# Scores of two attention heads: from 64 contraction rows each to 128 rows with the other head's queries zero

## The chip, the cores and the metric

The kernel runs on the 8 cores of one Trainium2 chip. Each core has TensorE (PE; its weight loads are shown as PEld), VectorE (DVE), ScalarE (ACT), GpSimd (POOL) and SyncE (SP), which run their own instruction lists in order and meet only at semaphores. The metric is the device time of the slowest core, in microseconds. The cores hold the same program; each has half a sequence of 8192 positions (4096 rows of x, after a halo of 2048 rows) and 16 of the 128 decode rows. They don't exchange data.

## What is computed

One layer: a normalised x goes through one wide projection, from which come the queries, keys and values of four attention groups and the gates.

```python
h = rms_norm(x, norm_gain)
parts = split(h @ w_in)                       # q, k, v of groups 1..3, of B; z_A, z_B, g_A, g_B
# mixer A: 8 heads of 64, groups (window, dilation) = (128, 1), (512, 4), (2048, 16)
#   query t reads t - j*d, j = 0..128; scores q.k/8 - slope*distance; q and k RMS-normalised per head
#   the three groups of a head are added, weighted by their softmax denominators
# mixer B: 8 query heads on 2 key/value heads, window 128, with a sink in the denominator
a = o_a * silu(z_A);  b = o_b * silu(z_B)
y = x + (sigmoid(g_A) * (a @ w_branch_a) + sigmoid(g_B) * (b @ w_branch_b)) @ w_out
```

The decode rows do the same against caches of 128, 512 and 2048 positions, and the shifted caches are written out, which is most of the DMA traffic. Only the prompt's attention is touched here.

## The kernel before

**Layout.** Features lie on the 128 partitions, positions along the row, in bf16. A chunk c of 128 features is a pair of heads: head h = 0 on partitions 0 to 63 (`H0`), head h = 1 on 64 to 127 (`H1`). Mixer A runs chunk by chunk (c = 0..3), in each over two superblocks of 2048 positions with four windows of 512; mixer B runs window by window with its four chunks inside. A projection unit (`norm_unit`, `v_unit`, `silu_unit`) is eight accumulating matmuls of 512 columns, or 32 of 128 for values, in one of three PSUM banks.

**A query on its way.** PE projects it (L1106). ACT squares it (L1322), PE sums the squares over each head with a block matrix (L1117), ACT takes Ln and Exp (L1346, L1348), and DVE multiplies the projection by gain and inverse norm (L1495). For group 1 and B that result goes straight into one of six tiles `QR`. Groups 2 and 3 read positions with a step of 4 or 16: their result goes to `SQ`, and POOL copies it in order of residues (L1752) into a `QR` tile or into `q3T`, which holds 2048 positions. These 64 copies and the 64 straight ones are the only writers of queries.

**A tile.** `band_tiles` (groups 1 and B) and `dil_tiles` (groups 2 and 3) cut a window into tiles of 512 score columns of one head: two tiles for each head and window and group, 512 in all. A tile's scores are three matmuls (128, 256 and 128 columns, bands) or four of 128, with keys as weights and queries moving (L1144). Both operands are cut to the 64 rows of the head. ACT takes Exp (L1363), DVE multiplies by the mask that holds the slopes (L1535), and PE multiplies the values (L1164) with all 128 rows, which are key positions. A window's last tile is followed by `fin`: DVE adds group 3's part (L1542) or copies (L1548), ACT inverts the denominators (L1375 to L1389), POOL applies the gate (L1759 to L1770), SP stores.

**What sets the order.** `make_order` writes one list at build time, and each engine's program walks it. After every projection unit it lets score tiles go at a rate that grows with the number that are ready; a tile's value matmuls follow its scores by `LAG` = 3 tiles; the block sum L1117 comes six matmuls into the next unit. So PE alternates between projection runs, score tiles and value tiles. Weight loads are DMAs from POOL's queue (L1722), cache copies are DMAs from ACT's queue (L1391), loads of x and stores of finished windows are on SP. The decode rows are prepared in pieces in stage B (L1574 copies rows that DMAs then write to the caches).

**Memory.** Region `RA` (32 KB a partition) holds the transposed halo `xTh` first, then `O3`, `q3T`, `QR`, `SZ`, `AS`, and in the last stage `WOUT` and four cache tiles `CT`.

The lines that cut the operands:

```python
rows = H0 if u.h == 0 else H1
for ks, kap, qap, c0, w in u.s:
    ins = pe.matmul(PS[3 + u.st][:, c0:c0 + w], lhsT=kap[rows, :], rhs=qap[rows, :], start=True, stop=True)
```

## Time and profile before

| | us |
|---|---|
| median of 3 runs | 2282.02 (2273.93 to 2332.05) |
| the profiled execution | 2275.69 |
| its span on the slowest core (core 5) | 2274.1 |
| spans of the eight cores | 2248.9 to 2274.1 |
| PE busy (matmuls) | 1896.1 (83%) |
| PEld busy | 1075.4 (47%) |
| DVE busy | 1248.9 (55%) |
| ACT busy | 1221.5 (54%) |
| POOL busy | 424.6 (19%) |
| mean granted TensorE clock, core 5 | 0.919 |

The profile is of one execution, on its slowest core. Busy times of an engine overlap with those of others. A matmul's duration has the array's latency in it, so "PE busy" says more than the array's work; how far apart matmuls start, which the chain of waits shows, is what they cost when they follow each other. The chain goes back from the last instruction, at each step to what released it. "issue" is time in which an engine waited for nothing that the profile shows. A granted clock of 1.00 is 2.4 GHz, 0.50 is 1.2 GHz; between them is a mixture in time. In names of tiles, ra, rb, rc and rd are the shared regions: ra holds queries, `O3` and gates, rc holds group 3's keys and values, rd those of groups 1, 2 and B.

### The profile page before, as it was taken

What the parts mean: (1) busy time and instruction counts of PE and PEld (TensorE: products, weight loads), DVE (VectorE), ACT (ScalarE), POOL (GpSimd) and SP (SyncE); (2) the same over time, 40 slices, a digit from 0 to 9 for tenths busy, and PEclk for the clock granted to TensorE, in tenths of its full rate; (3) what the DMA queues carried; (4) which work ended last, traced back from release to release, by engine and by line L of the source; (5) the groups of instructions that cost most, each with busy time, mean ns of one, the idle gap of its engine ahead of it and who ended that gap; (6) DMA issues with size and microseconds to landing.
All of it is one profiled execution on the core that took longest, in us unless ns stands there. A gap on an engine that the chain in (4) does not pass through costs nothing.

```text
span 2274.1 us, 44235 instructions; the slowest of 8 cores (2248.9 to 2274.1 us)
## 1 busy us (share of the span) xinstructions
PE 1896.1 (83%) x14352; PEld 1075.4 (47%) x14352; DVE 1248.9 (55%) x1948; ACT 1221.5 (54%) x2190; POOL 424.6 (19%) x513
## 2 busy tenths in 40 slices
PE   3677776988889888899788887775877999999996
PEld 1454544555546555565355554342433445444442
DVE  3544455455455454545445545674674667766763
ACT  3544565676666666667466666784887211111110
POOL 0132101212122121121211211331222111111111
PEclk8798888999999889999799988998997999999998
DMA  7498644589646794479954696899464588777665
GB/s 174 136 224 219 158 139 135 159 185 194 178 149 163 163 206 142 149 165 188 179 142 156 157 185 136 156 172 173 119 164 117 174 207 232 196 211 200 179 192 146
DMA packets 133134, 387.66 MB, mean 170 GB/s; under 512 B 15392, under 2 KB 87600, under 8 KB 128656
## 3 DMA queue, kind: packets, MB, share of 16 engines
q10 hardware_dynamic: 5680, 178.06, 32.3%
q1 hardware_dynamic: 97024, 119.95, 19.0%
q0 software_dynamic: 30208, 86.82, 18.3%
q8 instruction: 124, 2.03, 0.4%
q14 instruction: 98, 0.80, 0.2%
HBM read 360.08 MB, written 230.06 MB: 260 GB/s over the span
## 4 chain that ended last, share of the span: by engine, by line
PE 55%; ACT 17%; issue 11%; DVE 7%; DMA 7%; ACTq 2%; another core or an unknown queue 0%; POOL 0%; DVEq 0%; SPq 0%; POOLq 0%
PE ps L1106 16%; PE ps L1103 9%; PE ps L1217 8%; PE ps L1164 5%; PE ps L1144 5%; PE ps L1236 4%; ACT nl L1346 3%; PE ps L1249 3%; PE ps L1117 3%; DMA sa<-ra 3%; ACT expt L1363 2%; ACT sq L1322 2%; DVE pt L1535 2%; ACT nl L1338 2%; ACT nl L1336 1%
## 5 line engine op out<-in xcount | busy, mean ns | idle before, releaser
L1106 PE MATMUL ps<-xT,rw 128*128 128x512 bf16 x2368 | 632.2, 402 | 20.5 <-DMA xT<-scr_x 9.8
L1535 DVE TENSOR_TENSOR pt<-expt,mask 128x512 bf16<-128x512 f32 x512 | 386.3, 771 | 245.8 <-ACT expt L1363 229.7
L1106 PEld LDWEIGHTS ps<-xT,rw 128*128 128x128 bf16 x2368 | 236.9, 105 | 257.2 <-issue 69.6
L1363 ACT ACTIVATE expt<-ps 128x512 f32<-128x512 f32 x512 | 295.3, 596 | 78.9 <-PE ps L1144 69.6
L1346 ACT ACTIVATE nl<-ps,epsS 128x512 f32<-128x512 f32 x257 | 175.2, 682 | 165.1 <-PE ps L1117 163.8
L1322 ACT ACTIVATE sq<-ps 128x512 bf16<-128x512 f32 x257 | 149.3, 581 | 194.1 <-PE ps L1106 193.5
L1103 PE MATMUL ps<-rw,xT 128*128 128x128 bf16 x3328 | 238.8, 234 | 10.2 <-issue 10.0
L1103 PEld LDWEIGHTS ps<-rw,xT 128*128 128x128 bf16 x3328 | 227.1, 124 | 19.3 <-issue 13.7
L1117 PE MATMUL ps<-sq,bonesB 128*128 128x512 bf16 x257 | 102.5, 399 | 150.3 <-ACT sq L1322 131.1
L1164 PE MATMUL ps<-pt,rd 128*128 128x128 bf16 (+1 forms) x1280 | 189.2, 279 | 30.4 <-DVE tt L1548 20.9
L1752 POOL COPY ra<-sq 128x512 bf16<-128x512 bf16 x64 | 57.9, 905 | 655.1 <-DVE sq L1495 654.0
L1144 PE MATMUL ps<-ra,rd 64*128 64x128 bf16 (+1 forms) x1280 | 158.8, 239 | 22.4 <-ACT expt L1363 15.6
L1348 ACT ACTIVATE nl<-nl 128x512 f32<-128x512 f32 x257 | 160.5, 624 | 24.5 <-ACT nl L1346 1.2
L1759 POOL TENSOR_TENSOR ld<-ld,ra 128x512 f32<-128x512 f32 x64 | 73.8, 1153 | 486.3 <-ACT ld L1378 252.0
L1217 PE MATMUL ps<-xT,rc 128*128 128x512 bf16 x640 | 155.3, 391 | 7.0 <-ACT nl L1427 4.1
L1436 ACT ACTIVATE rw<-rw 128x8 f32<-128x8 f32 x64 | 13.3, 208 | 259.7 <-DVE rw L1636 259.7
L1164 PEld LDWEIGHTS ps<-pt,rd 128*128 128x128 bf16 x1280 | 102.0, 109 | 91.7 <-issue 75.9
L1144 PEld LDWEIGHTS ps<-ra,rd 64*128 64x128 bf16 x1280 | 78.1, 104 | 137.6 <-issue 127.1
L1249 PE MATMUL ps<-ra,rd 128*128 128x512 bf16 x512 | 122.7, 385 | 6.9 <-DVE ld L1601 6.1
L1236 PE MATMUL ps<-rw,rb 128*128 128x512 bf16 x512 | 121.9, 381 | 6.5 <-DVE rd L1596 6.5
L1117 PEld LDWEIGHTS ps<-sq,bonesB 128*128 128x128 bf16 x257 | 25.7, 100 | 205.9 <-issue 193.9
L1495 DVE SCALAR_TENSOR_TENSOR rd<-ps,qkgS,nl 128x512 bf16<-128x512 f32 (+2 forms) x90 | 65.1, 724 | 97.0 <-ACT nl L1348 92.9
(173 smaller groups left out, 2521.1 us busy)
## 6 DMA issues: line engine op xcount, KB each, us to landing
xT<-scr_x SPq DMA_DIRECT2D x40, 1024.0 KB, 9.3
sa<-ca ACTq DMA_DIRECT2D x32, 1020.0 KB, 8.9
ra<-ca POOLq DMA_DIRECT2D x48, 512.0 KB, 7.3
rw<-win POOLq DMA_DIRECT2D x72, 256.0 KB, 12.0
rb<-x SPq DMA_DIRECT2D x32, 512.0 KB, 5.6
rb<-xh SPq DMA_DIRECT2D x16, 512.0 KB, 8.3
scr_x<-xT POOLq DMA_DIRECT2D x8, 1024.0 KB, 8.5
scr_ab<-ra SPq DMA_DIRECT2D x64, 128.0 KB, 5.5
```

Of the source, the lines that this page charges most:

```text
L1103: ins = pe.matmul(bank[:, 128 * i:128 * i + 128], lhsT=x_of(u)[:, k, off:off + step * 127 + 1:step], rhs=wt[:, k, :], start=(k == 0), stop ...
L1106: ins = pe.matmul(bank[:, 0:u.ncols], lhsT=wt[:, n, :], rhs=rhs, start=(n == 0), stop=(n == 7))
L1117: pe.matmul(PS[3 + u.st][:, 0:u.ncols], lhsT=bonesB[:, :], rhs=SQ[u.si][:, 0:u.ncols], start=True, stop=True).then_inc(s_nsum, 1)
L1144: ins = pe.matmul(PS[3 + u.st][:, c0:c0 + w], lhsT=kap[rows, :], rhs=qap[rows, :], start=True, stop=True)
L1164: ins = pe.matmul(o(ub), lhsT=vap[:, 0:128] if u.h == 0 else vap[:, 64:192], rhs=PT[u.t % 4][:, c0:c0 + w], start=u.first and i == 0, stop ...
L1217: ins = pe.matmul(PS[u.bank][:, :], lhsT=WG[u.j][:, n, :], rhs=xT[:, n, 512 * u.w:512 * u.w + 512], start=(n == 0), stop=(n == 7))
L1236: ins = pe.matmul(PS[4 + half][:, :], lhsT=(WPA, WPB)[half][:, k, 128 * u.j:128 * u.j + 128], rhs=AB[u.gw % 2][:, 4 * half + k, :], start= ...
L1249: ins = pe.matmul(PS[UA if u.half == 0 else UB][:, :], lhsT=MIX[u.gw % 2][:, n, 128 * u.b:128 * u.b + 128], rhs=WOUT[:, n, 512 * u.half:51 ...
L1322: act.activation(out=SQ[u.si][:, 0:u.ncols], in_=PS[u.bank][:, 0:u.ncols], func=AF.Square).then_inc(s_sq, 1)
L1346: act.activation(out=nl[:, 0:u.ncols], in_=PS[3 + u.st][:, 0:u.ncols], func=AF.Ln, bias=epsS[:, 0:1], scale=1.0).then_inc(s_ln, 1)
L1363: act.activation(out=EXPT[u.t % 3][:, :], in_=PS[3 + u.st][:, :], func=AF.Exp, scale=0.125).then_inc(s_exp, 1)
L1535: dve.tensor_tensor(out=PT[u.t % 4][:, :].rearrange("p (a c) -> p a c", c=256), in0=EXPT[u.t % 3][:, :].rearrange("p (a c) -> p a c", c=25 ...
```

## The change

A query tile gets a second plane: `q3T` is [128, 2, 2048] and each `QR` [128, 2, 512]. Plane h holds head h's queries on its own 64 partitions and zeros on the others. The score matmul takes all 128 rows of keys and of plane h, so the other head's keys meet zeros. The zeros are written once, by four DVE memsets ahead of the first query norm with residues; afterwards only the head's own half of each plane is written. For that, the 64 straight query norms become two instructions of 64 partitions, and each of the 64 residue copies becomes two of 64 partitions, the second behind a wait for the first. `RA` grows by 10 KB. Three small output tiles (`BKF`, `BKO`, `BVO`) move into the later `CT[1]`, with waits for the last score of mixer A before they are written and for their stores before `CT` is loaded.

```diff
-    BKF = sb("bkf", [128, 512], F32)
-    BKO = sb("bko", [128, 128], F32)
-    BVO = sb("bvo", [128, 128], F32)
...
-    RA = Region("ra", 32 * 1024)
+    RA = Region("ra", 42 * 1024)
...
-    q3T = RA.carve([128, SBT], BF16)
-    QR = RA.many(6, [128, 512], BF16)
+    q3T = RA.carve([128, 2, SBT], BF16)
+    QRA = RA.carve([128, 12, 512], BF16)
+    QR = [QRA[:, 2 * i:2 * i + 2, :] for i in range(6)]
...
+    BKF, BKO, BVO = CT[1][:, 0:512], CT[1][:, 512:640], CT[1][:, 640:768]
...
-                q3v = q3T.rearrange("p (r i) -> p r i", r=16)[:, :, 32 * w:32 * w + 32]
+                q3v = q3T.rearrange("p h (r i) -> p h r i", r=16)[:, :, :, 32 * w:32 * w + 32]
...
-                uq1 = norm_unit((k, CH_Q(1, c)), xfill[w], "x", 0, [(ALL, QR[q1])], q_tile=qr_tile[q1])
-                uq2 = norm_unit((k, CH_Q(2, c)), xfill[w], "x", 2, qdst=QR[q2].rearrange("p (r i) -> p r i", r=4), step=4, q_tile=qr_tile[q2])
+                uq1 = norm_unit((k, CH_Q(1, c)), xfill[w], "x", 0, [(H0, QR[q1][H0, 0, :]), (H1, QR[q1][H1, 1, :])], q_tile=qr_tile[q1])
+                uq2 = norm_unit((k, CH_Q(2, c)), xfill[w], "x", 2, qdst=QR[q2].rearrange("p h (r i) -> p h r i", r=4), step=4, q_tile=qr_tile[q2])
...
-                    band_tiles(after, c, h, K1S[cu], V1S[cu], K1S[pv_], V1S[pv_], [us[-3]], QR[q1], True)
+                    band_tiles(after, c, h, K1S[cu], V1S[cu], K1S[pv_], V1S[pv_], [us[-3]], QR[q1][:, h, :], True)
...
-            uq = job(norm_unit((k, CH_BQ(c)), xfill[w], "x", 6, [(ALL, QR[qi])], q_tile=qr_tile[qi]))
+            uq = job(norm_unit((k, CH_BQ(c)), xfill[w], "x", 6, [(H0, QR[qi][H0, 0, :]), (H1, QR[qi][H1, 1, :])], q_tile=qr_tile[qi]))
...
-                rows = H0 if u.h == 0 else H1
+                q.wait_ge(s_qzero, 4)
                 for ks, kap, qap, c0, w in u.s:
-                    ins = pe.matmul(PS[3 + u.st][:, c0:c0 + w], lhsT=kap[rows, :], rhs=qap[rows, :], start=True, stop=True)
+                    ins = pe.matmul(PS[3 + u.st][:, c0:c0 + w], lhsT=kap, rhs=qap, start=True, stop=True)
...
                 if u.ck[0] == "b":
+                    q.wait_ge(s_score, last_a + 1)
                     act.activation(out=BVO[:, :], in_=PS[u.bank][:, 384:512], func=AF.Copy).then_inc(s_vo, 1)
...
+                if u is first_q:
+                    q.wait_ge(s_proj, last_halo + 1)
+                    for i, R in ((0, H1), (1, H0)):
+                        dve.memset(q3T[R, i, :], 0.0).then_inc(s_qzero, 1)
+                        dve.memset(QRA[R, i:12:2, :], 0.0).then_inc(s_qzero, 1)
...
-                    pool.tensor_copy(out=u.qdst, in_=SQ[u.si][:, :].rearrange("p (i r) -> p r i", r=u.step)).then_inc(s_qre, 1)
+                    qsrc = SQ[u.si][:, :].rearrange("p (i r) -> p r i", r=u.step)
+                    pool.tensor_copy(out=u.qdst[H0, 0], in_=qsrc[H0]).then_inc(s_qr0, 1)
+                    q.wait_ge(s_qr0, u.r + 1)
+                    pool.tensor_copy(out=u.qdst[H1, 1], in_=qsrc[H1]).then_inc(s_qre, 1)
...
+                q.wait_ge(d_bo[0], 16)
+                q.wait_ge(d_bo[1], 16)
                 ct_load(0)
                 ct_load(1)
```

The tiles of group B, of groups 2 and 3 and of the last window take the plane of their head in the same way; the last key norm of B waits for the last score of mixer A as its value copy does.

## Rows read from the trace of the kernel before

**Rows 1.** Two stages: us, busy us of each engine, granted clock, DMA share, GB/s.

```profile
245.00:1440.00 1195.00, 1013.55 (x8383) 622.88 (x8381) 606.71 (x887) 775.04 (x1338) 219.34 (x221) 0.91 0.68 162
1440.00:1755.00 315.00, 237.00 (x1528) 114.21 (x1526) 199.67 (x316) 247.38 (x418) 83.50 (x77) 0.91 0.75 155
```

**Rows 2.** Chain of waits by line, shares of 245 to 1440, then 1440 to 1755.

```profile
by line: PE ps L1106 24.4%; PE ps L1103 13.1%; issue 11.8%; PE ps L1164 9.1%; PE ps L1144 8.0%; ACT nl L1346 4.0%; PE ps L1117 3.7%; ACT expt L1363 2.8%; ACT sq L1322 2.6%; DVE pt L1535 2.1%; DVE tt L1542 1.8%; ACT nl L1338 1.8%; ACT ld L13
...
by line: DMA sa<-ra 20.0%; issue 15.9%; PE ps L1106 9.7%; ACT expt L1363 7.2%; ACT ld L1386 5.2%; ACT nl L1346 5.1%; ACT nl L1338 4.4%; ACT nl L1336 3.5%; DVE pt L1535 3.2%; ACT sq L1322 2.9%; PE ps L1164 2.7%; PE ps L1117 2.4%; PE ps L1144
```

**Rows 3.** Pieces of the chain: start, us, what; groups 3, band, 2.

```profile
605.46 0.28 PE ps L1103 x5
605.74 0.39 PE ps L1144 x4
606.13 0.33 PE ps L1164 x4
...
617.40 0.32 PE ps L1144 x3
...
618.71 1.29 PE ps L1106 x6
620.00 0.22 PE ps L1117
...
620.65 0.34 PE ps L1144 x4
```

**Rows 4.** Weight loads in order of time: start, us, what, idle before it.

```profile
617.33 0.17 PEld L1144 LDWEIGHTS ps<-ra,rd 64*128 64x128 bf16 x3 [0.42 <-issue]
```

**Rows 5.** Forms of the score matmuls: count, busy us, mean ns, idle before.

```profile
L1144 PE MATMUL ps<-ra,rd 64*128 64x128 bf16 x1024 | 158.5, 227 | 22.4 <-ACT expt L1363 15.6 <-DVE ra L1574 5.1 <-ACT ra L1400 0.7
...
L1144 PE MATMUL ps<-ra,rd 64*128 64x256 bf16 x256 | 73.5, 287 | 0.0
...
L1144 PE MATMUL ps<-ra,rc 64*128 64x128 bf16 x512 | 59.1, 237 | 0.1
```

**Rows 6.** The exp of score tiles (L1363) in the two stages.

```profile
245.00:1440.00 1195.00, 227.55 (x393) 0.91 0.68 162
1440.00:1755.00 315.00, 67.75 (x119) 0.91 0.75 155
```

**Rows 7.** DVE forms: count, busy us, mean ns, idle before.

```profile
L1495 DVE SCALAR_TENSOR_TENSOR ra<-ps,qkgS,nl 128x512 bf16<-128x512 f32 x64 | 48.0, 750 | 89.5 <-ACT nl L1348 89.3
...
L1495 DVE SCALAR_TENSOR_TENSOR rd<-ps,qkgS,nl 64x512 bf16<-64x512 f32 x16 | 12.0, 750 | 8.4 <-ACT nl L1348 8.2
...
L1500 DVE COPY rd<-rd 64x512 bf16<-64x512 bf16 x8 | 2.4, 305 | 0.8
```

**Rows 8.** POOL forms, the same columns.

```profile
L1752 POOL COPY ra<-sq 128x512 bf16<-128x512 bf16 x64 | 57.9, 905 | 655.1 <-DVE sq L1495 654.0
...
L1770 POOL TENSOR_TENSOR ra<-tt,ld 128x512 bf16<-128x512 f32 x32 | 43.9, 1372 | 10.2 <-POOL ld L1759 8.8 <-DVE tt L1548 1.4
L1765 POOL TENSOR_TENSOR ra<-tt,ld 64x512 bf16<-64x512 f32 x32 | 42.7, 1333 | 8.6 <-POOL ld L1759 8.6
```

**Rows 9.** A copy and two mask multiplies, then all multiplies: min/median/max ns.

```profile
536.06 1.10 POOL L1752 COPY ra<-sq 128x512 bf16<-128x512 bf16 x1 [3.14 <-DVE sq L1495]
...
536.16 2.16 DVE L1535 TENSOR_TENSOR pt<-expt,mask 128x512 bf16<-128x512 f32 x2 [0.29 <-ACT expt L1363]
...
L1535 DVE TENSOR_TENSOR pt<-expt,mask x512: 670/692/1774, 250.5 to 1754.3; 128x512 bf16<-128x512 f32 x171
```

**Rows 10.** A stall in order of time; then the 4 us after it.

```profile
501.37 0.63 ACT L1375 ACTIVATE ld<-tt 64x512 f32<-64x512 f32 x1 [1.73 <-DVE tt L1542]
...
505.41 0.58 PE L1117 MATMUL ps<-sq,bonesB 128*128 128x512 bf16 x1 [2.79 <-ACT sq L1322]
...
504.00:508.00 4.00, 2.59 (x17) 1.76 (x18) 2.21 (x4) 2.92 (x5) 3.59 (x4) 0.62 0.48 60
```

**Rows 11.** Wait behind the decode rows: us in total, times, longest.

```profile
PE ps L1117 <- DVE ra L1574: 18.2, 1, 18.2
```

More of the change, by code:

```diff
@@ L389, in build_program @@
     s_skp, s_sred, s_sbia, s_spb, s_svp = sem("skp"), sem("sred"), sem("sbia"), sem("spb"), sem("svp")
-    s_qre, s_ones, s_ldm, s_asm, s_as0 = sem("qre"), sem("vones"), sem("ldm"), sem("asm"), sem("as0")
+    s_qre, s_qr0, s_qzero, s_ones, s_ldm, s_asm, s_as0 = sem("qre"), sem("qr0"), sem("qzero"), sem("vones"), sem("ldm"), sem("asm"), sem("as0")
     d_wb, d_xst, d_xt, d_scrx = sems("dwb", NWB), sems("dxst", 4), sems("dxt", 4), sems("dscrx", 4)
@@ L683, in build_program @@
                 for h in (0, 1):
-                    dil_tiles(after, c, h, 16, kc3, r0, kp3, r0, vc3, r0, vp3, r0, q3_units, q3T, r0,
+                    dil_tiles(after, c, h, 16, kc3, r0, kp3, r0, vc3, r0, vp3, r0, q3_units, q3T[:, h, :], r0,
                               lambda r: (lambda ps: ps[:, 128 * (r % 4):128 * (r % 4) + 128]), True, Fin("ev3", h, c, r0=r0))
@@ L709, in build_program @@
                 for h in (0, 1):
-                    band_tiles(after, c, h, K1S[cu], V1S[cu], K1S[pv_], V1S[pv_], [us[-3]], QR[q1], True)
-                    dil_tiles(after, c, h, 4, K2S[cu], 0, K2S[pv_], 0, V2S[cu], 0, V2S[pv_], 0, [us[-2]], QR[q2], 0,
+                    band_tiles(after, c, h, K1S[cu], V1S[cu], K1S[pv_], V1S[pv_], [us[-3]], QR[q1][:, h, :], True)
+                    dil_tiles(after, c, h, 4, K2S[cu], 0, K2S[pv_], 0, V2S[cu], 0, V2S[pv_], 0, [us[-2]], QR[q2][:, h, :], 0,
                               lambda r: (lambda ps: strided(ps, r, 4, 128)), False, fins[h])
@@ L758, in build_program @@
                 kv = c // 2
-                band_tiles(after, c, h, ks[kv], vs[kv], kps[kv], vps[kv], [uq], QR[qi], True, fins[h])
+                band_tiles(after, c, h, ks[kv], vs[kv], kps[kv], vps[kv], [uq], QR[qi][:, h, :], True, fins[h])
             qr_tile[qi] = fins[1].t_last = len(A) - 1
@@ L1047, in build_program @@
     NX = count["xld"]
+    first_q = next(u for u in M if u.kind == "norm" and u.step)
+    last_halo = max(u.p for u in M[:n_halo] if u.kind in ("norm", "v"))
     last_sproj = max(u.p for u in M if u.kind == "sproj")
@@ L1488, in vector_program @@
                     if u.ck[0] == "b":
+                        q.wait_ge(s_score, last_a + 1)
                         outs.append((ALL, BKF[:, :]))
```

## The prediction, made before the changed kernel ran

> **What bounds the kernel now.** I read the stages first [rows 1]. Attention with the three dilated groups runs from 245 to 1440 us, group B from 1440 to 1755, and the merge and output follow; the change touches little outside these two. The reader should see that in the first PE is busy 1014 of 1195 us and ACT 775, while in the second ACT leads with 247 of 315 us (79%) and PE has 237. Then the chain of waits, cut at the same times [rows 2]. In the first stage it is mostly PE: projections (L1106, L1103), weighted values (L1164) and scores (L1144). In the second it is two DMA writes (20%) and many ACT lines, and PE's tile lines hold under 3% each.
>
> Then the chain inside dense stretches [rows 3]. Five projection matmuls of 128 columns take 0.28 us, so 0.056 us each. A score tile and a value tile together always stream 8 x 128 columns, which at that rate is 0.45 us. The value tile takes 0.33 us throughout, the score tile 0.39 in group 3, 0.32 in a band and 0.34 in group 2: pairs of 0.72, 0.65 and 0.67. The extra has no waiting engine in it. The weight loads say what it is [rows 4]: before the first 64-row load PEld sits idle for 0.42 us put down to "issue". In a run of equal matmuls loads go ahead of the matmuls; at each passage from 128 rows to 64 and back they don't, and the array empties.
>
> **What goes: two passages per score tile.** The forms of L1144 [rows 5] give the tiles: 256 matmuls of 256 columns, one to a band tile, so 256 band tiles; 512 from rc at four to a tile, 128 tiles of group 3; 1024 - 2 x 256 = 512 others at four, 128 tiles of group 2. With 128 rows in every matmul each pair should cost 0.45 us: 256 x 0.20 + 128 x 0.27 + 128 x 0.22 = 51 + 35 + 28 = 114 us of PE time. The columns streamed stay the same. This is the largest term, and the trace has no 64-row score with both neighbours at 64 rows to prove it; its bounds are 0 (the extra belongs to the change of operand, not of rows) and 114. I take 114, as changes of operand without a change of rows, from L1103 to L1117 or L1106, show nothing beyond the columns: 1.29 us for six and 0.22 for one of 512 [rows 3].
>
> **What of it lies on the path.** The exp instructions, one per tile, put 393 tiles in the first stage and 119 in the second [rows 6]. First stage: the chain holds 8.0% of 1195 = 96 us of L1144 and 9.1% = 109 us of L1164. All their tiles cost 393 x 0.35 = 138 and 393 x 0.33 = 130 us at full clock, and about a tenth more at the granted clock of 0.91 [rows 1]: 151 and 143. So 63% and 76%, say 70%, are on the path. Saved there: 393 x 0.23 x 0.70 = 63 us. Second stage: 2.7% of 315 = 8.5 us of 119 x 0.33 = 39, 22%; 119 x 0.20 x 0.22 = 5 us. Together 68. When those waits shorten, others become the last: ACT, in its order, has 65% of the first stage filled, and the stall of [rows 10] shows its form. ACT waits 1.73 us for the sum of a finished window, then does three operations for it, and PE sits 2.79 us at L1117 for a square queued behind them. Such stalls start earlier by what PE gains, but end only when ACT is through. I keep four fifths: 54 us; bounds 30 and 68, and 114 if stalls shrink too (a rival).
>
> **What is added, and where.**
> - DVE, query norms of group 1 and B: 64 instructions on 128 partitions [rows 7] become 128 on 64. The 64-partition form costs the same 750 ns, so 64 x 0.75 = 48 us, half in each stage. They delay what stands behind them on DVE, mask multiplies above all. Those hold 2.1% of 1195 = 25 us of the chain out of 393 x 0.69 = 271 [rows 9], so 9%: 24 x 0.09 = 2 us. In stage B DVE goes from 200 to 224 of 315 us (71%) beside a full ACT; by the chain 3.2% x 315 = 10 of 82, 12%, 3 us, and I take 4. Bounds 2 and 24. The queries themselves wait for nothing there that PE's row shows.
> - POOL: 64 residue copies become 128, with a wait of POOL for its own first copy. A 64-partition operation takes as long as a 128-partition one (L1765 and L1770), so 64 x 0.905 = 58 us more [rows 8]. Behind them in POOL's queue stand weight loads' DMAs and the gating of finished windows. Nobody waits for L1752 in the trace, and POOL fills 19% of the span, so 0 on the path; if that cover were gone, 58. ACT's squares wait for a copy four norms back, also 0.
> - The port: where a copy and a mask multiply meet, the multiply loses. A copy began at 536.06 and ran 1.10 us; the two multiplies from 536.16 took 2.16 us together, not 1.38, the median being 692 ns [rows 9]. That is 0.8 us each time; if half of the new copies meet one, 32 x 0.8 = 26 us of DVE, at 9% on the path 2 us. Bounds 0 and 26. The Trainium skill ("SBUF — State Buffer", SBUF: two separate sides) says that a DVE operation with two SBUF inputs and a GpSimd operation exclude each other for a whole instruction; the trace agrees, and were each exclusion on the path the sum would be 24 us worse.
> - Four memsets, once: 2 x 2048 and 2 x 3072 columns of 64 partitions. Nearest row: copies of 512 such columns at 305 ns [rows 7], so 20 x 0.305 = 6 us of DVE ahead of the first query norm with residues, where PE has few free banks. Bounds 0 and 6; I take 3. Their wait for the last halo projection stands after that projection's own DVE work, so 0; PE's wait for them is over once, 0.
> - Clock: 114 - 54 = 60 us of PE work becomes PE idle, against 1195 - 1014 = 182 idle now. After a 2.79 us stall the granted clock of 504 to 508 us was 0.62 [rows 10], part of it at 1.2 GHz. A third more idle could take the mean from 0.91 to 0.88; on some 650 us of PE on the path that is 20. Bounds 0 and 20; I take 5, since stalls grow rather than multiply.
> - Two writes of decode rows hold 20% of the second stage, 63 us, and PE stood 18.2 us behind them [rows 11]. They wait in queues full of cache copies, and reaching them earlier doesn't land them as much earlier: 2 us given back, bounds 0 and 15.
> - The new place of three output buffers, their waits and the two waits before the cache loads: all on work finished long before, 0.
>
> A rule speaks against the change. In [rows 3] the 64-row score tiles run one after another at the column rate and none overlaps another. The Trainium skill ("TensorE: Matmul & The Clock Gate", Part 3: Packing small matmuls) says that matmuls in distinct row groups run at once, which full rows give up; had the heads' scores overlapped, half of 512 x 0.22 us, 57, would be lost, but the trace shows nothing to lose.
>
> **The sum.** 54 - 2 - 4 - 2 - 3 - 5 - 2 = 36 us. The profiled execution took 2275.7 us (span 2274.1), so 2240; the median of the three runs, 2282, is 6 above it, and I say 2242.
>
> **Rivals.**
> - PE's stalls shrink with it. If ACT's waits for PE, like the 1.73 us one, are what starts each stall, nearly all 114 us come through: 114 - 18 = 96, some 2180 to 2186. For: ACT is idle a third of stage one, and waits for PE there. Against: ACT and DVE pieces on the chain, which PE's speed doesn't shorten. It reaches from 2165 to 2218. 15%.
> - Absorbed. ACT and DVE take over in most windows and PE only waits longer: 30 of 68 on the path, less 18, so 2264 to 2270, reaching 2258 to 2290. For: B shows it in full. Against: in [rows 3] whole stretches are PE alone. 20%.
> - Slower. DVE's queue in stage B and around the finished windows turns last: the second norm and the blocked multiply hold back the values, ACT's three exp buffers fill, and ACT, the busiest there, waits. At the upper prices 48 + 26 + 6 = 80 us against 54: 26 slower, 2302 to 2308. It decides once DVE's additions are on the path for over two thirds; the chain has about a tenth. 3%.
> - The passage cost isn't due to the rows; then only the 18 us of costs stay: 2294 to 2300. Against it [rows 4], where loads between equal forms show no idle time. 2%.
>
> **How the numbers follow.** The forecast case, 2222 to 2262, has 60%. The range 2202 to 2274 adds the slow edge of the first rival and most of the second. A change under 2%, 46 us, can't be told from none here: faster needs under 2236. That is all of the first rival and four tenths of the forecast case: 0.40. Slower by over 2% (above 2328) is the far end of the slower rival and of disturbances: 0.03. The rest, 0.57.
>
> **What would show it.** In the chain a score tile and its values take 0.45 us instead of 0.65 to 0.72, and the idle of 0.42 before L1144's loads is gone; if not, the first step is wrong. PE busy falls but its waits for ACT at L1117 grow by tens of us; if they don't, the first rival holds. DVE gains about 80 us, half of it in norms of 64 partitions; more mask multiplies stand above their median of 692 ns. PE shows no wait for POOL. The second stage shortens by 5 us or less. If its DVE waits grow on ACT's side, the slower rival has begun.

## The result, and the profile after

The changed kernel takes 2267.68 us (median of 20 runs, 2248.92 to 2370.24) beside 2281.01 for the kernel before, run in turn with it (20 runs). The ratio of undisturbed runs is 0.9936, with a 95% interval of 0.9911 to 0.9961: faster by 14.6 us (8.9 to 20.3), where 36 to 39 were forecast. That is clear of noise, and at 0.6% it is under the 2% from which the prediction calls a change faster. (The highest times are runs in which one die had a lower clock; the ratios, and the means that are said to be "over the runs of the ratio", leave them out.) In the two profiled executions the mean span of the eight cores fell by 17.8 us, from 2259.5 to 2241.7, while the slowest core went only from 2274.1 (core 5) to 2266.6 (core 0).

The page of after: a line of busy times, then the engines' shares of the chain that ended last.

```profile
PE 1774.2 (78%) x14138; PEld 1099.7 (49%) x14352; DVE 1303.5 (58%) x2016; ACT 1215.6 (54%) x2190; POOL 488.6 (22%) x577
...
PE 47%; ACT 19%; issue 13%; DVE 9%; DMA 8%; ACTq 2%; another core or an unknown queue 1%; DVEq 0%; POOL 0%; SPq 0%; POOLq 0%
```

PE's busy time fell by 122 us from 1896.1, DVE's rose by 55 and POOL's by 64. The two slowest cores happen to be the one with the most PE busy time before and the one with the least after; in the mean of the eight cores it fell by 89 us, from 1882 to 1793. The two stages of [rows 1], in the same columns (us, busy us of PE, PEld, DVE, ACT and POOL, granted clock, DMA share, GB/s), on core 0 of after:

```profile
245.00:1440.00 1195.00, 929.25 (x8419) 647.01 (x8539) 637.45 (x930) 775.35 (x1347) 282.56 (x284) 0.90 0.75 164
1440.00:1755.00 315.00, 222.69 (x1490) 125.12 (x1514) 220.45 (x345) 248.25 (x420) 87.42 (x80) 0.91 0.69 154
```

PE has 84 us less to do in the first stage (57 in the mean of the eight cores, with 2% more matmuls in the stretch), and about as much work of the other engines passed in those 1195 us as before (395 exp instructions now, 393 in [rows 6]). So what PE gained it spends waiting. The chain of waits by line, the same two stretches as in [rows 2]:

```profile
by line: PE ps L1107 20.2%; issue 15.0%; PE ps L1104 11.1%; PE ps L1165 5.3%; ACT nl L1348 5.0%; ACT expt L1365 4.5%; PE ps L1145 4.2%; DMA xT<-scr_x 4.1%; ACT sq L1323 3.2%; DVE pt L1543 3.1%; PE ps L1118 2.5%; another core or an unknown q
...
by line: DMA sa<-ra 18.4%; issue 17.4%; PE ps L1107 8.4%; ACT expt L1365 8.0%; ACT ld L1388 5.3%; ACT nl L1348 5.3%; ACT nl L1340 4.4%; ACT nl L1338 3.5%; DVE pt L1543 3.1%; ACT sq L1323 2.6%; DVE rd L1503 2.4%; PE ps L1118 2.1%; PE ps L116
```

(Line numbers moved by one or more: scores L1145, values L1165, projections L1107 and L1104, block sum L1118, square L1323, exp L1365.) Scores and values went from 17.1% to 9.5%, more than by their cost, and in their place stand ACT's lines, the masks, and one that [rows 2] don't have among their leading ones: DMA xT<-scr_x with 4.1%, 49 us.

**The passages are gone.** Pieces of the chain (start, us, what), to hold against [rows 3]: a tile of group 2 (from 481.95), a band tile (484.63), and two of group 3:

```profile
481.95 0.22 PE ps L1145 x4
482.17 0.22 PE ps L1165 x4
...
484.63 0.22 PE ps L1145 x3
484.85 0.22 PE ps L1165 x3
...
611.37 0.26 PE ps L1145 x4
611.64 0.22 PE ps L1165 x4
...
614.07 0.25 PE ps L1145 x4
614.32 0.24 PE ps L1165 x4
614.59 0.07 issue
614.66 0.59 ACT expt L1365
615.25 0.85 ACT ra L1371
...
616.20 0.70 ACT nl L1348
...
618.00 0.99 ACT expt L1365 x2
```

Pairs of 0.72 (group 3), 0.65 (bands) and 0.67 us (group 2) are now 0.48, 0.44 and 0.44: 0.24, 0.21 and 0.23 less each, or by the tile counts of [rows 5] 31 + 54 + 29 = 114 us. At 614.6 the chain leaves PE for ACT and stays with it until 624, where in [rows 3] it ran through PE at the same times. The weight loads of after in order of time (start, us, what; an idle time before a load would stand behind it in brackets):

```profile
608.29 0.65 PEld L1104 LDWEIGHTS ps<-rw,xT 128*128 128x128 bf16 x8
608.89 0.33 PEld L1145 LDWEIGHTS ps<-ra,rc 128*128 128x128 bf16 x4
609.14 0.28 PEld L1165 LDWEIGHTS ps<-pt,rc 128*128 128x128 bf16 x4
```

The 0.42 us of [rows 4] isn't there. The Trainium skill ("TensorEngine Tiling (Array Packing)", Key Properties) says that a change of tiling mode drains TensorE; the trace agrees, with 0.21 to 0.24 us for the two changes that a score tile brought.

**The memsets.** Order of time from 214 us on core 0 of after (start, us, engine and line, what, and in brackets the idle time before it):

```profile
214.45 1.76 DVE L1489 MEMSET ra<- 64x2048 bf16 x1 [2.31 <-ACT nl L1350]
...
216.81 2.62 DVE L1490 MEMSET ra<- 64x3072 bf16 x1 [0.59 <-ACT nl L1350]
219.91 1.76 DVE L1489 MEMSET ra<- 64x2048 bf16 x1 [0.48 <-issue]
222.26 2.62 DVE L1490 MEMSET ra<- 64x3072 bf16 x1 [0.59 <-issue]
224.80 0.62 DVE L1503 SCALAR_TENSOR_TENSOR sq<-ps,qkgS,nl 128x512 bf16<-128x512 f32 x1
...
225.57 2.72 PE L1107 MATMUL ps<-xT,rw 128*128 128x512 bf16 x6 [10.13 <-DVE sq L1503]
```

They hold DVE from 214.45 to 224.8, the norms behind them release no bank, and PE stands for 10.13 us, all of it lost.

**A new wait.** What PE waited for from 262 to 1440 us on core 0 (engine and line, what it waited for, us in total, times, longest), then the first matmul of the chunk that begins at 850:

```profile
PE ps L1118 <- ACT sq L1323: 55.3, 30, 5.1
PE ps L1107 <- DMA xT<-scr_x: 34.0, 3, 12.9
...
PE ps L1104 <- ACT sq L1323: 25.9, 13, 4.5
...
850.00 2.34 PE L1107 MATMUL ps<-xT,rw 128*128 128x512 bf16 x5 [12.86 <-DMA xT<-scr_x]
```

At each of three changes of chunk the normalised x is loaded anew, and on this core it comes late each time. The queue that loads it is SP's; two of its issues, and then that of the same load on core 0 of before, in the same columns:

```profile
799.35 19.37 SPq L1855 DMA_DIRECT2D xT<-scr_x  x1
818.81 20.98 SPq L1845 DMA_DIRECT2D rc<-scr_kh  x1
```

```profile
796.51 0.53 SPq L1842 DMA_DIRECT2D xT<-scr_x  x1
```

An issue that took 0.53 us on core 0 of before took 19.37 here, and SP stood in it. This load landed 50 us after its issue began, that of before after 19. Mean over the eight cores, PE's wait for x rose from 3.8 to 14.9 us, with 34.0 on core 0, the slowest.

For the rest of the text I cut each core's trace by its exp instructions: until the first, four chunks of 96 (c0 to c3), group B, and what follows. Means of the eight cores, us, with PE's waits from 262 to 1440 us in the last two columns:

| kernel | to first score | c0 | c1 | c2 | c3 | B | rest | span | PE waits | of it for x |
|---|---|---|---|---|---|---|---|---|---|---|
| before | 251.0 | 330.2 | 281.7 | 277.8 | 260.7 | 338.0 | 520.0 | 2259.5 | 171 | 4 |
| after | 262.4 | 327.2 | 273.9 | 276.0 | 253.4 | 332.3 | 516.5 | 2241.7 | 230 | 15 |
| full rows alone | 250.1 | 323.6 | 275.1 | 273.4 | 250.2 | 335.5 | 518.6 | 2226.5 | 225 | 15 |
| after, 64-row operands | 262.1 | 329.0 | 284.3 | 280.5 | 260.4 | 336.0 | 520.6 | 2272.8 | 179 | 5 |

The first stage and B together gained 26 us, and 11 were lost ahead of the first score.

### The profile page after: what moved, and what is told of

It is laid out like the page before. It is cut to its first block, busy times and chain, and to the rows that moved or that the text cites. A ratio compares the mean times of both kernels' runs of the same rounds, so it can differ in the third digit from the quotient of the medians.

```text
span 2266.6 us, 44220 instructions; the slowest of 8 cores (2215.8 to 2266.6 us)
## 1 busy us (share of the span) xinstructions
PE 1774.2 (78%) x14138; PEld 1099.7 (49%) x14352; DVE 1303.5 (58%) x2016; ACT 1215.6 (54%) x2190; POOL 488.6 (22%) x577
## 4 chain that ended last, share of the span: by engine, by line
PE 47%; ACT 19%; issue 13%; DVE 9%; DMA 8%; ACTq 2%; another core or an unknown queue 1%; DVEq 0%; POOL 0%; SPq 0%; POOLq 0%
PE ps L1107 14%; PE ps L1218 8%; PE ps L1104 7%; PE ps L1237 4%; ACT nl L1348 4%; ACT expt L1365 4%; PE ps L1250 3%; PE ps L1165 3%; ACT sq L1323 3%; DMA sa<-ra 3%; PE ps L1145 2%; DMA xT<-scr_x 2%; DVE pt L1543 2%; PE ps L1118 2%; ACT nl L1340 2%
## 5 line engine op out<-in xcount | busy, mean ns | idle before, releaser
L1107 PE MATMUL ps<-xT,rw 128*128 128x512 bf16 x2254 | 611.4, 404 | 70.0 <-DMA xT<-scr_x 34.0
L1107 PEld LDWEIGHTS ps<-xT,rw 128*128 128x128 bf16 x2368 | 236.7, 105 | 300.0 <-issue 116.5
L1365 ACT ACTIVATE expt<-ps 128x512 f32<-128x512 f32 x512 | 293.1, 596 | 70.8 <-PE ps L1145 60.6
L1104 PE MATMUL ps<-rw,xT 128*128 128x128 bf16 x3328 | 230.8, 230 | 68.7 <-ACT sq L1323 28.0
L1323 ACT ACTIVATE sq<-ps 128x512 bf16<-128x512 f32 x257 | 149.3, 581 | 219.6 <-PE ps L1107 219.3
L1104 PEld LDWEIGHTS ps<-rw,xT 128*128 128x128 bf16 x3328 | 219.6, 122 | 26.6 <-issue 20.7
L1165 PE MATMUL ps<-pt,rd 128*128 128x128 bf16 (+1 forms) x1280 | 186.7, 278 | 35.3 <-DVE tt L1556 23.2
L1761 POOL COPY ra<-sq 64x512 bf16<-64x512 bf16 x64 | 57.7, 902 | 613.9 <-DVE sq L1503 536.3
L1145 PE MATMUL ps<-ra,rd 128*128 128x128 bf16 (+1 forms) x1280 | 157.3, 240 | 39.4 <-ACT expt L1365 29.4
L1118 PE MATMUL ps<-sq,bonesB 128*128 128x512 bf16 (+1 forms) x219 | 85.9, 392 | 100.8 <-ACT sq L1323 88.5
L1218 PE MATMUL ps<-xT,rc 128*128 128x512 bf16 x623 | 149.7, 384 | 10.0 <-ACT ld L1388 4.2
L1145 PEld LDWEIGHTS ps<-ra,rd 128*128 128x128 bf16 x1280 | 106.6, 110 | 97.6 <-issue 62.0
L1438 ACT ACTIVATE rw<-rw 128x8 f32<-128x8 f32 x64 | 13.3, 208 | 261.5 <-DVE rw L1644 261.5
L1165 PEld LDWEIGHTS ps<-pt,rd 128*128 128x128 bf16 x1280 | 118.1, 112 | 53.1 <-issue 44.3
L1503 DVE SCALAR_TENSOR_TENSOR ra<-ps,qkgS,nl 64x512 bf16<-64x512 f32 (+1 forms) x129 | 96.7, 750 | 81.9 <-ACT nl L1350 78.0
L1118 PEld LDWEIGHTS ps<-sq,bonesB 128*128 128x128 bf16 x257 | 25.4, 99 | 219.1 <-issue 207.4
```

What stands on the lines that cost most here:

```text
L1104: ins = pe.matmul(bank[:, 128 * i:128 * i + 128], lhsT=x_of(u)[:, k, off:off + step * 127 + 1:step], rhs=wt[:, k, :], start=(k == 0), stop ...
L1107: ins = pe.matmul(bank[:, 0:u.ncols], lhsT=wt[:, n, :], rhs=rhs, start=(n == 0), stop=(n == 7))
L1145: ins = pe.matmul(PS[3 + u.st][:, c0:c0 + w], lhsT=kap, rhs=qap, start=True, stop=True)
L1165: ins = pe.matmul(o(ub), lhsT=vap[:, 0:128] if u.h == 0 else vap[:, 64:192], rhs=PT[u.t % 4][:, c0:c0 + w], start=u.first and i == 0, stop ...
L1218: ins = pe.matmul(PS[u.bank][:, :], lhsT=WG[u.j][:, n, :], rhs=xT[:, n, 512 * u.w:512 * u.w + 512], start=(n == 0), stop=(n == 7))
L1323: act.activation(out=SQ[u.si][:, 0:u.ncols], in_=PS[u.bank][:, 0:u.ncols], func=AF.Square).then_inc(s_sq, 1)
```

## The experiments

The theory after the result had three parts: full rows bring only some 25 us because ACT (its norms, gates and exps in one order) takes over the chain; the memsets cost 10; the waits for x are a third bound. The rivals: the split norms and second copies cost much more than said, or the saved PE time was hidden by one engine alone, whose removal would bring back the 68 us. Ratios are to the kernel before, run in turn with each, with 95% intervals; the us beside a ratio are the median of all runs. Gains and differences in us are worked out from the ratios, as shares of 2281, unless mean spans are named.

### The change cut in two

**`e1_rows_only`**: the kernel before, its one-plane queries kept, with all 128 rows in both operands. Both heads' products are summed in the scores.

```diff
-                rows = H0 if u.h == 0 else H1
...
-                    ins = pe.matmul(PS[3 + u.st][:, c0:c0 + w], lhsT=kap[rows, :], rhs=qap[rows, :], start=True, stop=True)
+                    ins = pe.matmul(PS[3 + u.st][:, c0:c0 + w], lhsT=kap, rhs=qap, start=True, stop=True)
```

> The kernel before with one edit: both operands of the score matmul keep all 128 rows, with the one-plane queries of before. No zero planes, no split norms, no second copy, no memsets. The scores are then the sum of both heads' (that part of the computation is changed). It has the whole gain on PE and none of the added work. Theory 1 (PE's passages are gone, but the waits for ACT take most of it back): about 30 us under the kernel before, ratio 0.985 to 0.990. Theory 2 (PE's gain comes through on the path and the added work on DVE and POOL eats it): 55 to 65 us under before, ratio 0.971 to 0.976. Theory 3 (the gain is lost in DMA waits at the changes of chunk): like theory 1 in time, but with PE idle for transfers of x instead of for ACT.

Measured: 0.9882 (0.9836 to 0.9928), 2252.53 us. So full rows by themselves, with nothing added, are worth 27 us (16 to 37). Its windows (columns as in [rows 1]):

```profile
245.00:1440.00 1195.00, 944.28 (x8497) 656.85 (x8620) 629.64 (x927) 799.90 (x1387) 233.39 (x235) 0.91 0.71 169
```

PE is 69 us below [rows 1] in the same stretch with somewhat more work in it (x8497 for x8383), DVE and POOL are as they were, and yet little comes through. The loss isn't in what the change adds. PE's waits rose here as in after, to 225 us, and those for x to 15, so full rows alone bring both the waits for the other engines and those for x.

**`e2_planes_64`**: the changed kernel with its operands cut to 64 rows again (the diff above the other way round, on after).

> The changed kernel with the score matmuls cut back to the 64 rows of the head, from the same planes: all the added work and none of the gain. Theory 1: the added work costs little beyond the 10 us of the memsets, 12 to 20 us over before, ratio 1.005 to 1.009. Theory 2: 40 us or more over before, ratio above 1.017. Theory 3 says nothing of it beyond theory 1.

Measured: 1.0049 (1.0018 to 1.0080), 2288.08 us: all that was added costs 11 us (4 to 18). In the table it is 13.3 us by the mean of cores, 11.1 of them before the first score. So the 64 split norms and 64 second copies cost some 2 us together, too little to tell from nothing by these intervals. The two halves add up: -27 + 11 = -16 for -14.6 measured.

**`e3_zero_pool`**: the changed kernel with the four memsets on POOL, ahead of its first residue copy.

```diff
-                if u is first_q:
-                    q.wait_ge(s_proj, last_halo + 1)
-                    for i, R in ((0, H1), (1, H0)):
-                        dve.memset(q3T[R, i, :], 0.0).then_inc(s_qzero, 1)
-                        dve.memset(QRA[R, i:12:2, :], 0.0).then_inc(s_qzero, 1)
...
             elif what == "norm":
+                if u is first_q:
+                    q.wait_ge(s_proj, last_halo + 1)
+                    for i, R in ((0, H1), (1, H0)):
+                        pool.memset(q3T[R, i, :], 0.0).then_inc(s_qzero, 1)
+                        pool.memset(QRA[R, i:12:2, :], 0.0).then_inc(s_qzero, 1)
```

> The changed kernel with the four memsets on POOL, ahead of its first residue copy, instead of on DVE. All theories: if the 10 us wait at 215 us is only the memsets' place, the stretch before the first score shortens by 8 to 11 us and the time by as much, ratio to before 0.988 to 0.990. If POOL is slow at it and its weight loads come late, nothing is won.

Measured: 0.9924 (0.9890 to 0.9958), 2259.30 us. POOL's instructions in order of time on core 6:

```profile
206.92 1.80 POOL L1752 MEMSET ra<- 64x2048 bf16 x1
208.66 2.65 POOL L1753 MEMSET ra<- 64x3072 bf16 x1
...
213.11 2.65 POOL L1753 MEMSET ra<- 64x3072 bf16 x1
```

POOL is as fast as DVE here and nobody waits for it: the stretch to the first score is 251.4 us, as in the kernel before. The mean span of the cores fell by 6.8 us to 2234.9 in the profiled executions, and by 7 over the runs of the ratio. The ratio itself fell only from 0.9936 to 0.9924, 3 us where 8 to 11 were expected, and its interval overlaps that of after. So of the 11 us the stretch before the first score is sure, and how much of them reaches the slowest core isn't shown: in this execution core 6 spans 2272.0, 37 above the mean.

### Who took over

**`e4_late_fin`** (on after) and **`e7_before_late_fin`** (on before): ACT's three operations for a finished window of mixer A move behind the next norm's Ln and Exp, so that PE's block sum doesn't wait through them, as it did in [rows 10].

```diff
+        def act_order():
+            held = []
+            for item in order:
+                if item[0] == "fin" and item[1].kind == "A" and item[1].h == 1:
+                    held.append([item, 0])
+                    continue
+                yield item
+                if item[0] == "norm" or item[0] == "sstep" or item[0] == "fin" and item[1].kind == "B":
+                    for h in held:
+                        yield h[0]
+                    held = []
...
-        for what, u, n in order:
+        for what, u, n in act_order():
```

> The changed kernel with ACT's three operations for a finished window of mixer A (Ln, Ln, Exp) moved behind the next norm's Ln and Exp in ACT's order. Theory 1: the stalls at the block sum that begin with ACT waiting for the window's sum shrink; 10 to 40 us under the changed kernel, ratio to before 0.976 to 0.989. Theories 2 and 3: within 5 us of the changed kernel, ratio 0.991 to 0.996.

> The kernel before with ACT's three operations for a finished window of mixer A behind the next norm's Ln and Exp, as in the changed kernel with that order (ratio 0.983). Theory 1, in its form that these very stalls hide PE's gain: the order alone gives 5 to 15 us here, ratio 0.993 to 0.998, and full rows gain 25 to 35 us on top of it. If the stalls are a cost of their own: 20 to 25 us here, ratio 0.989 to 0.991, and full rows gain the same 15 us as before.

Measured: 0.9834 (0.9788 to 0.9880), 2243.98 us, on after; 0.9903 (0.9867 to 0.9939), 2256.85 us, on before. ACT in order of time on core 5 of `e7_before_late_fin`, at the place of [rows 10]:

```profile
501.19 0.69 ACT L1360 ACTIVATE nl<-ps,epsS 128x512 f32<-128x512 f32 x1 [0.69 <-PE ps L1117]
501.96 0.63 ACT L1362 ACTIVATE nl<-nl 128x512 f32<-128x512 f32 x1
502.62 0.63 ACT L1389 ACTIVATE ld<-tt 64x512 f32<-64x512 f32 x1
```

The norm's pair now stands ahead, and the wait of 1.73 us for DVE is gone. That is worth 22 us without full rows, and the whole change on top gives 16 (0.9903 - 0.9834), about the 14.6 it gave with the old order. Had these stalls hidden PE's gain, 25 to 35 were expected on top. The 16 have an interval of 13 each way, which alone doesn't exclude that; the mean spans over the runs of the ratio do, with 7 us (each against its own reference), where they gave 16 with the old order. So these stalls were not what swallowed PE's gain; they are a cost of their own, there in both kernels. Reached earlier, the chunk changes cost more: PE waits 33 to 47 us a core for x in `e4_late_fin`, up to 42 in `e7_before_late_fin`.

**`e5_before_nobulk`** and **`e6_after_nobulk`**: both kernels without the copies of mixer A's caches, 176 DMAs beside everything else (only the last copy of the list stays).

```diff
+    RCOPY = [(cb_d[:, 1:128, :].rearrange("n r c -> n (r c)"), sb_d[:, 0:127, :].rearrange("n r c -> n (r c)"))]
```

> The kernel before without the 176 cache copies of mixer A that ACT issues (the caches of A are not copied, only the new rows are written; this part of the work is left out). It is the reference for the next run. Theory 1 (waits for ACT take PE's gain back): 0 to 15 us under the kernel before. Theory 3 (transfers take it back): the same, as this kernel has few waits for x.

> The changed kernel without the same 176 cache copies (left out). To be read against the run before it. Theory 1: with transfers out of the way the change gains the 15 us that it has with them and the 11 us by which waits for x grew: 20 to 30 us under the run before it. Theory 3: 45 us or more under it. If transfers play no part: 15 us.

Measured: 0.9769 (0.9712 to 0.9826), 2216.70 us, and 0.9663 (0.9607 to 0.9719), 2195.18 us. The first was expected at 0 to 15 us by every theory and brought 53: the copies cost the kernel before far more than its few waits for x told. Between the two lie 24 us, memsets included, where the same pair with copies has 14.6; with the 11 for the memsets full rows are worth some 35. PE's wait for x is gone, yet its waits still rise from 158 to 211 us. So the transfers hid at most a part, 10 us by these two pairs, with an interval about as wide.

**`e9_before_light_act`** and **`e10_after_light_act`** (the second with its memsets on POOL): ACT's second operation of each norm and the last two of each silu work on one column, and a norm's first is Exp in place of Ln, with the number of instructions, the waits and the order kept (of the edit, the norm's lines are shown). Norms and gates are no longer computed. ACT's busy time on the slowest core falls from 1221 to 1054 us.

```diff
-                act.activation(out=nl[:, 0:u.ncols], in_=PS[3 + u.st][:, 0:u.ncols], func=AF.Ln, bias=epsS[:, 0:1], scale=1.0).then_inc(s_ln, 1)
+                act.activation(out=nl[:, 0:u.ncols], in_=PS[3 + u.st][:, 0:u.ncols], func=AF.Exp, scale=-0.5).then_inc(s_ln, 1)
...
-                act.activation(out=nl[:, 0:u.ncols], in_=nl[:, 0:u.ncols], func=AF.Exp, scale=-0.5).then_inc(s_rn, 1)
+                act.activation(out=nl[:, 0:1], in_=nl[:, 0:1], func=AF.Exp, scale=-0.5).then_inc(s_rn, 1)
```

> The kernel before with less work on ACT: the second of a norm's two operations and the last two of a SiLU gate's three run on one column instead of 512, and the norm's first is Exp in place of Ln (so the norms and gates are not the ones asked for). Some 170 us of ACT's 1221 go. It is the reference for the next run. Theory 1 (PE waits for ACT's order): 30 to 90 us under the kernel before, as PE's waits at the block sum shorten. A theory in which DVE or transfers hold PE: under 15 us.

> The changed kernel with its memsets on POOL and the same light ACT. To be read against the run before it; with full ACT the same pair stood at 0.9924, some 17 us. Theory 1: with ACT light, PE is the last to arrive more often and full rows gain 35 to 60 us. If it isn't ACT that takes PE's gain back (but DVE, or transfers): 10 to 25 us as with full ACT.

Measured: 0.9747 (0.9720 to 0.9774), 2218.54 us, and 0.9615 (0.9584 to 0.9647), 2187.18 us. The change brings 30 us here, against 17 for the same pair with ACT's full work (`e3_zero_pool`), which lies between what was expected if ACT hid the gain (35 to 60) and if it didn't (10 to 25). By the mean spans over the runs of the ratio it is 28 against 23. So ACT hid 5 to 13 us, which its pair alone hardly tells from noise. Beside the squares, x is now a large wait; PE's waits on core 1 of `e10_after_light_act`:

```profile
PE ps L1118 <- ACT sq L1323: 69.1, 33, 4.6
PE ps L1107 <- DMA xT<-scr_x: 51.2, 3, 17.4
```

By the mean of the cores it waits 47 us for x without full rows and 55 with them.

**`e13_before_light_nobulk`** and **`e14_after_light_nobulk`**: both reductions at once (the second again with memsets on POOL).

> The kernel before with the light ACT and without the 176 cache copies of mixer A (both left out as in the runs with one of them alone). It is the reference for the next run. If ACT's order and the transfers each held PE, with light ACT showing 47 us of waits for x a core, this kernel loses those waits: 95 to 125 us under the kernel before, ratio 0.945 to 0.958.

> The changed kernel with memsets on POOL, light ACT and no copies, to be read against the run before it. Full rows gave 17 us with both in place, 32 without the copies (memsets taken off), 31 with light ACT. If the two bounds hid PE's gain between them: 50 to 75 us. If what hides it is neither, but the fixed delay of each hand-over from PE to ACT to DVE and back: 30 to 40 us.

Measured: 0.9121 (0.9087 to 0.9154), 2084.21 us, and 0.8939 (0.8907 to 0.8972), 2043.26 us. This is the telling pair. A lighter ACT alone had brought 58 us and fewer transfers alone 53; together they bring 200, where 95 to 125 were expected. Two bounds stood close behind each other, and taking one away showed the other. A part of the 200 is the clock: over the runs of the ratio the granted clock is 0.950 here, beside 0.921 in the kernel before that ran in turn with it and 0.928 and 0.929 with one reduction alone. PE holds 65% of this kernel's chain of 2082 us, some 1350 us, and at 0.921 that would take some 40 us longer, an estimate from these figures. With both reductions the change is worth 41 us, more than in any pair before, and between what was expected if the two bounds hid the whole gain (50 to 75) and if neither did (30 to 40). By mean spans it is 42 against 23 with everything in place (`e3_zero_pool`): this difference is clear of noise. Core 2 of `e14_after_light_nobulk` shows what is left:

```profile
PE ps L1118 <- ACT sq L1323: 43.4, 21, 4.3
...
PE ps L1104 <- DVE pt L1538: 13.6, 5, 3.5
PE ps L1165 <- DVE tt L1551: 13.2, 13, 1.4
PE ps L1165 <- DVE pt L1538: 10.5, 14, 2.6
```

No x among them. PE's waits rise from 111 to 161 us from the one kernel to the other, in hand-overs: 17 us at the square, 11 at the sum of a window, 8 at the mask, 5 at a norm's Ln. That the order fixes the place of these, and that the 50 us and the 41 are the two parts of the 114, is my reading; no run takes the order away.

### Putting it together

**`e11b_pool_late`**: after with memsets on POOL and the late window operations.

> The changed kernel with both mended costs that stand alone: memsets on POOL (11 us before the first score) and ACT's operations for a finished window behind the next norm. If they add up: 0.978 to 0.979 of before. If the time won before the first score is lost again in waits for x: 0.982 to 0.984.

Measured: 0.9823 (0.9772 to 0.9874), 2251.96 us, no better than `e4_late_fin`, whose memsets are still on DVE. The first score comes 9.5 us earlier (252.7 for 262.2 in the means), chunks and B together are longer by 16 and the rest by 4, and the mean span of 2231.1 is above the 2220.4 of `e4_late_fin`. PE waits 36 to 51 us a core for x, 4 more in the mean than in `e4_late_fin`, and 6 more for B's keys (rd<-scr_kb). So at most 10 of these 20 us are seen in waits of PE for transfers. The two ran on different chips, with kernels before whose mean spans over the runs of the ratio differ by 9 us (2269 and 2259), so spans set side by side say little. What is sure is that the 11 us don't show in the ratio; where they go isn't.

**`e8_all`**: besides, no cache copies are issued in the 24 units around each chunk change; the others carry them.

```diff
+        starts = [i for i, u in enumerate(M) if u.kind == "hld" and u.slot in K3S]
+        for s0 in starts[1:]:
+            for u in M[s0 - 12:s0 + 12]:
+                u.copyw = 0
         n_copy = sum(u.copyw for u in M)
```

> The changed kernel with the memsets on POOL, the later ACT operations for finished windows, and no cache copies issued in the 24 units around each change of chunk (the others are issued more densely). If the three costs are separate: 11 us from the memsets, 23 from the order, and some 20 to 30 of the 41 us of waits for x that the kernel with the later ACT operations showed on its cores; ratio to before 0.963 to 0.972. If denser copies elsewhere only move the waits: 0.976 to 0.981.

Measured: 0.9802 (0.9739 to 0.9864), 2230.57 us. PE's waits on its slowest core:

```profile
PE ps L1122 <- ACT sq L1341: 84.0, 58, 5.5
...
PE ps L1149 <- DMA rd<-scr_kb: 18.6, 1, 18.6
...
PE ps L1111 <- DMA rw<-win: 12.7, 2, 11.3
...
PE ps L1111 <- DMA xT<-scr_x: 0.6, 1, 0.6
```

The wait for x is nearly gone (3.6 us in the mean of the cores), and chunks c0 to c2 are some 35 us shorter together than in `e4_late_fin`, but c3 is 15 longer, B 10 and the end 8. Two other transfers come late in its place, B's keys (rd<-scr_kb) and the weights (rw<-win): 10 and 12 us in the mean, where `e4_late_fin` had 3 and 2. The copies cost where they now stand.

**`e12_shift_copies`**: `e8_all` with the weight of copies in the last stage doubled (`copyw` 0.25 to 0.5 at its four places).

> The kernel with memsets on POOL, later ACT operations and no cache copies around the changes of chunk, with twice the weight of cache copies in the last stage (gates, merge, output: 48 instead of 28 of 177 copies). There PE runs nearly alone and transfers fill about 0.7 of the queues. If copies cost by standing in the way of x and weights in attention: 10 to 20 us under the kernel without the shift, ratio 0.971 to 0.976. If the last stage's own loads then come late: 0.980 or more.

Measured: 0.9818 (0.9785 to 0.9850), 2233.32 us. Attention is shorter again (c0 308.8, c1 252.8, c2 249.5, c3 238.4, B 343.5), and the last stage takes 569.4 us instead of 524.5. Before 1440 us PE no longer waits for any transfer; in the last stage, from 1700 us on, DVE waits for loads. On the slowest core (7) it is 43 us, where core 7 of `e8_all` has 8:

```profile
DVE rd L1648 <- DMA ra<-ca: 42.8, 9, 12.3
```

The same cost, moved once more.

The best versions are `e8_all`, `e12_shift_copies` and `e4_late_fin`, with ratios of 0.980 to 0.983 whose intervals overlap. Each is faster than the kernel before, and the whole interval of each lies below that of the changed kernel; which of them is best stays open.

## Why the prediction was right or wrong

**What an idle of 0.42 us before the loads meant: right.** The pairs were put at 0.45 us and came to 0.44 to 0.48, and by the pairs shown all 114 us of PE work went. PE's busy time in the mean of the cores says 89, at a clock that fell by 0.7%, some 12 us of such a total. The bound of 0 and the rival that put the cost down to something else are refuted.

**"I keep four fifths": the step that failed.** Of 68 us on the path, 54 were to come through. `e1_rows_only` holds that step with only the clock and the decode rows beside it, so by the prediction's own terms it should have given 54 - 5 - 2 = 47. It gave 27 (16 to 37). With those 7 added back, 34 of the 68 came through: a half in place of four fifths, and 20 us of the term were missing, nearly the whole miss between 36 and 14.6. The chain's share of 63 to 76% says what was last in the trace that was read. It doesn't say how far behind the next one was. Here the two next were close: ACT's order, and the transfers that bring x at a chunk change. `e9` and `e10` put the share that ACT hides at some 13 us (30 for 17; 5 by mean spans), `e5` and `e6` that of the transfers at some 10 (24 for 14.6, memsets in both; 12 by mean spans), and both out of the way gave 41 for 17. Only the last is clear of noise: with intervals of 6 to 14 us each way on the single ratios, the two can't be sized apart. The 41 with 2 for the split norms and some 5 for the clock added back are 48 of the 68; what takes the rest stays open, and the 68 were read from a trace in which both bounds stood. The prediction did see ACT as the next, and sized it by one stall; that stall turned out to be something else, a cost of some 22 us that is there with full rows and without (`e7` and `e4`). The waits for x it didn't see at all: in the kernel before PE waited 9.8 us for them on core 5, in one place, too little to look at. That was the sign. A transfer that ends just before it is needed shows no wait and has no slack: at the change of chunk near 560 us, x landed 14 us before its first use on core 5, but within 1.1 us of it on cores 0, 1, 3, 4 and 6.

**The rival "absorbed" came nearest**, in the time (2258 to 2290 for 2268) and in half of the mechanism: PE does wait more, but for transfers as well as for ACT and DVE. It had 30 - 18, the runs show 27 - 11.

**The sum of the costs agreed by luck.** What the change adds was put at 2 + 4 + 2 + 3 = 11 us, and `e2_planes_64` measured 11; but almost all of it is the memsets, put at 3.

**Split norms, second copies and the port: 2 + 4 + 2 forecast, some 2 measured** (`e2_planes_64`, outside the stretch before the first score). The forms of after (line, count, busy us, mean ns, idle before), to hold against [rows 7] to [rows 9]:

```profile
L1543 DVE TENSOR_TENSOR pt<-expt,mask 128x512 bf16<-128x512 f32 x512 | 385.4, 771 | 248.4 <-ACT expt L1365 232.1 <-PE ps L1165 13.5 <-issue 0.5
L1503 DVE SCALAR_TENSOR_TENSOR ra<-ps,qkgS,nl 64x512 bf16<-64x512 f32 x128 | 95.9, 750 | 81.9 <-ACT nl L1350 78.0 <-PE ps L1145 2.7
...
L1763 POOL COPY ra<-sq 64x512 bf16<-64x512 bf16 x64 | 63.5, 991 | 8.6 <-POOL ra L1761 0.4
L1761 POOL COPY ra<-sq 64x512 bf16<-64x512 bf16 x64 | 57.7, 902 | 613.9 <-DVE sq L1503 536.3 <-PE ps L1145 76.3 <-POOL ra L1779 0.4
```

The norms cost the 48 us of DVE that were said, and the forecast of 80 in all was 25 too high, because the third part of it, multiplies slowed by copies, didn't come: their mean is still 771 ns and their median 692, so the sign "more multiplies above 692" didn't come either. The second copy of a pair takes 991 ns where the first takes 902; why isn't shown. POOL at 0 was right; PE never waited for it.

**Memsets: 3 forecast, at most 6; 11 measured.** Two errors. The rate was taken from a copy, 0.60 ns a column, and a memset took 1.76 us for 2048 and 2.62 for 3072, 0.86 and 0.85 ns a column: 8.8 us of DVE, with 1.6 us between them. And I halved what should have been taken whole, though the same sentence said that PE has few free banks there. The Trainium skill ("VectorE: DVE Perf Modes", Zero memsets can be issued as uint32 (trn2)) says that a memset's time goes by elements whatever their type, so that zeros written as 4-byte words take half. By these two rows that would be an estimate of 4.4 us; no run here shows it. Moving the memsets to POOL hid them before the first score.

**The clock: 5 forecast.** Over the whole span the mean of the granted clock of the eight cores went from 0.924 to 0.917, and in the first stage from 0.914 to 0.905. On some 650 us of PE on the path there, 0.009 of 0.91 is 6 us, an estimate that bears out the 5. The 0.88 that bounded it from above didn't come. After a long stall the clock did fall; core 0 of after from 225.5 us on, behind the 10.13 us of the memsets:

```profile
225.50:229.50 4.00, 3.93 (x12) 1.51 (x13) 0.58 (x1) 0.68 (x1) 2.70 (x3) 0.63 0.16 9
```

0.63 of full speed for 4 us, as 0.62 behind the stall in [rows 10]: part of it at 1.2 GHz.

**The decode rows: 2 given back.** Their share of B's chain is 18.4% for 20.0%, and B is shorter by 5.7 us in the mean of cores, where 5 were allowed. PE's wait behind them at the block sum [rows 11] shrank from 18.3 to 10.9 us in the mean, so nothing was given back there.

**Its own signs.** PE's waits for ACT's squares at L1118 were to grow by tens of us. In the mean of the cores PE's waits at L1118 for the square went from 80.7 to 94.0, 13 us; the other 46 of the 59 went elsewhere. By what PE waited for, ACT has 30 of the 59 (squares 13, exp 10, a norm's Ln 7), transfers 13 (x 11), DVE 10, and 6 show no releaser. So the sign named too small a place, and its "if they don't, the first rival holds" misled: that rival's 2165 to 2218 didn't come. The gain wasn't taken by one engine, and so no single cure brought it back.

## What to carry to other kernels

The share of an engine in the chain of waits sets what a faster engine can bring at most while the other waits stay, but what comes through is set by the second-last arrival: before counting it, look at how close the other operands land, above all those that show no wait. Where two resources are near the bound, an experiment that relieves only one shows little (58 and 53 us here, and 200 together), so relieve both before calling either harmless. One-time work goes to an engine that nobody waits for, at its own measured rate.

## What the runs showed of the hardware

- A passage between 128-row and 64-row matmuls cost 0.10 to 0.12 us, at the 2.4 GHz level: a score tile has two of them, and its pair with the values took 0.21 to 0.24 us less with full rows. Full-row score matmuls stream 512 columns in 0.22 to 0.26 us.
- Memsets of bf16 zeros on 64 partitions took 0.86 ns a column on DVE and 0.88 on POOL (1.80 us for 2048), where POOL's copies take 1.76 (902 ns for 512).
- An SP queue's issue of one load took 0.53 us in one kernel and 19.37 in another at the same place, and the loads landed 19 and 50 us after. The DMA share was about 1.2 at that time in both (packets overlap), so the share doesn't tell the two apart.
- With the 176 copies and some 170 us of ACT's work both left out the kernel took 200 us less, with one alone 53 and 58; the granted clock rose to 0.950 with both, and to 0.928 and 0.929 with one.
